# Adding each expert pair's outputs to their tokens on TensorE, in place of storing and fetching them

## What was changed

No output is stored to `y_rows` and none is fetched. For every pair DVE finds the gate of each row (`row_gates`) and writes a matrix of zeros and ones, rows by tokens (`hots`). The gate goes into `gated_out`. ACT copies the outputs to an F32R tile (`high`), DVE subtracts that from them into a second one (`low`), and PE multiplies both by the matrix (`sum_pair`, in the middle of the next pair's second `gate_up`); DVE adds the four results to `h1_tok` (`add_pair`). The last pair still goes through `residual` and `sum_last`, in f32. After it, DVE no longer adds fetched rows.

```diff
+            def row_gates(p, a):
+                ...
+                STT(out=gate_at[:], in0=dest_of[:], scalar=row_no[:, a:a + 1], in1=gate_of[:], op0=ALU.is_equal, op1=ALU.mult,
+                    accum_out=row_gate[:, a:a + 1]).then_inc(gate_found, 1)
+            def hots(p, rows_at):
+                ...
+                for a in range(2):
+                    TS(hot_half[:, a, :], dest_of[:, 0:SEQ], row_no[:, 2 + a:3 + a], None, ALU.is_equal).then_inc(half_hot, 1)
+                for a in range(2):
+                    dve.wait_ge(half_hot, 2 * p + a + 1)
+                    STT(out=hot[:, a, :], in0=dest_of[:, SEQ:], scalar=row_no[:, 2 + a:3 + a], in1=hot_half[:, a, :],
+                        op0=ALU.is_equal, op1=ALU.add).then_inc(hot_rdy, 1)
+            def low(p, a):
+                dve.wait_ge(y_hi_in, 2 * p + a + 1)
+                TT(y_lo[:, a, :], ysb[:, a, :], y_hi[:, a, :].bitcast(F32), ALU.subtract).then_inc(y_lo_in, 1)
+            def add_pair(p):
+                ...
+                for r in range(NQB):
+                    dve.wait_ge(sum_full, NQB * p + r + 1)
+                    TT(halves(h1_tok, r), mid_banks(r), halves(h1_tok, r), ALU.add).then_inc(sum_kept, 1)
...
             def gated_out(p, a):
                 dve.wait_ge(used2[a], 2 * p + 2)
-                if not (isinstance(p, int) and p == 0):
-                    dve.wait_ge(y_stored[a], 32 * p)
-                dve.tensor_tensor(ysb[:, a, :], ps[:, 5 + a, :], gate_row[:], ALU.mult).then_inc(y_done[a], 1)
+                dve.wait_ge(gate_found, 2 * p + a + 1)
+                STT(out=ysb[:, a, :], in0=ps[:, 5 + a, :], scalar=row_gate[:, a:a + 1], in1=gate_row[:], op0=ALU.mult, op1=ALU.mult).then_inc(y_done[a], 1)
...
-            def y_out(p, a):
+            def high(p, a):
                 act.wait_ge(y_done[a], p + 1)
-                for n in range(2):
-                    act.dma_start(y_rows[bass.ds((2 * p + a) * MOE_ROWS + 1, MOE_ROWS), n * SEQ:(n + 1) * SEQ],
-                                  ysb[n * MOE_ROWS:(n + 1) * MOE_ROWS, a, :]).then_inc(y_stored[a], 16)
+                act.activation(y_hi[:, a, :], ysb[:, a, :], ACT.Copy).then_inc(y_hi_in, 1)
...
+            def sum_pair(p):
+                pe.wait_ge(hot_rdy, 2 * p + 2)
+                pe.wait_ge(y_lo_in, 2 * p + 2)
+                for r in range(NQB):
+                    if r >= 2:
+                        pe.wait_ge(sum_kept, NQB * p + r - 1)
+                    for a in range(2):
+                        for y in (y_hi, y_lo):
+                            for n in range(2):
+                                k = slice(n * MOE_ROWS, (n + 1) * MOE_ROWS)
+                                ins = pe.matmul(mid_banks(r)[:, n, :], hot[k, a, r * P:(r + 1) * P], y[k, a, :],
+                                                start=(a == 0 and y is y_hi), stop=(a == 1 and y is y_lo))
+                    ins.then_inc(sum_full, 1)
...
-                gate_up(p, 1)
+                gate_up(p, 1, lambda: sum_pair(p - 1))
                 if not last:
+                    pe.wait_ge(sum_kept, NQB * p - 1)
                     turn_x(p + 1)
+                pe.wait_ge(sum_kept, NQB * p)
...
             for r in range(NQB):
                 dve.wait_ge(sum_rdy, r + 1)
-                dve.wait_ge(rows_back[r], 32)
-                y0, y1, h, v = y_back[0][:, r, :], y_back[1][:, r, :], h1_tok[:, r, :], v_tok[:, r, :]
-                halves = y0.rearrange("p (n d) -> p n d", n=2)
-                step(STT(out=halves, in0=halves, scalar=gate12[:, r:r + 1], in1=sum_banks(r), op0=ALU.mult, op1=ALU.add))
-                STT(out=h, in0=y1, scalar=gate12[:, NQB + r:NQB + r + 1], in1=y0, op0=ALU.mult, op1=ALU.add).then_inc(h2_rdy, 1)
-                dve.wait_ge(h2_rdy, r + 1)
-                step(STT(out=v, in0=h, scalar=1.0, in1=final_row[:], op0=ALU.mult, op1=ALU.mult, accum_out=v_sum[:, r:r + 1]))
+                h = sum_banks(r)
+                if r < 2:
+                    dve.wait_ge(h_squared, r + 1)
+                else:
+                    TT(halves(h1_tok, r), h, halves(h1_tok, r), ALU.add).then_inc(h2_rdy, 1)
+                    dve.wait_ge(h2_rdy, r - 1)
+                    h = halves(h1_tok, r)
+                step(STT(out=halves(v_tok, r), in0=h, scalar=1.0, in1=final_row[:].rearrange("p (n d) -> p n d", n=2), op0=ALU.mult, op1=ALU.mult,
+                         accum_out=v_sum[:, r:r + 1]))
```

More of the change, by code:

```diff
@@ L270, in build @@
         tixI = at("tixI", 157, [P, 2 * NQB], I32)
-        destI = at("destI", 157.125, [P, 2 * NQB], I32)
         tokI = at("tokI", 157.25, [P, NQB], I32)
@@ L287, in build @@
         ysb = at("ysb", 128, [P, 2, SEQ])
-        y_back = [at("y_back0", 0, [P, NQB, D]), at("y_back1", 132, [P, NQB, D])]
+        dest_of, gate_of = at("dest_of", 132, [P, 2 * SEQ]), at("gate_of", 136, [P, 2 * SEQ])
+        gate_at, hot_half = at("gate_at", 144, [P, 2 * SEQ]), at("hot_half", 148, [P, 2, SEQ])
+        y_hi, y_lo = at("y_hi", 152, [P, 2, SEQ], F32R), at("y_lo", 172, [P, 2, SEQ], F32R)
+        v_squares = at("v_squares", 0, [P, NQB, D])
         v_tok = at("v_tok", 96, [P, NQB, D])
[L290 to L294, removed]
+        hot = at("hot", 140, [P, 2, SEQ], F32R)
+        row_no, row_gate = lam_prod[:, 0:4], lam_prod[:, 4:6]
         h1_tok = at("h1_tok", 16, [P, NQB, D])
@@ L340, in build @@
         u_rows = nc.dram_tensor("u_rows", (SEQ, D), F32, kind="Internal").ap()
-        y_rows = nc.dram_tensor("y_rows", (2 * MOE_ALL * MOE_ROWS + 1, D), F32, kind="Internal").ap()
         ps = ctx.enter_context(nc.psum_tensor("ps", [P, 8, SEQ], F32))
@@ L377, in build @@
         sil_done, hid_done, ht_full, ht_done = (sem(n) for n in ("sil_done", "hid_done", "ht_full", "ht_done"))
-        y_done, y_stored = [sem(f"y_done{a}") for a in range(2)], [sem(f"y_stored{a}") for a in range(2)]
-        rows_back = [sem(f"rows_back{r}") for r in range(NQB)]
+        y_done, y_hi_in, y_lo_in = [sem(f"y_done{a}") for a in range(2)], sem("y_hi_in"), sem("y_lo_in")
+        h_squared = sem("h_squared")
         h1_turned, h1_kept, row_in, h2_rdy, v_mean, v_squared, v_scale, v_rdy, v_rest_rdy, v_turned, x_rdy = (sem(n) for n in (
             "h1_turned", "h1_kept", "row_in", "h2_rdy", "v_mean", "v_squared", "v_scale", "v_rdy", "v_rest_rdy", "v_turned", "x_rdy"))
-        zero_in, hot_made, hot_turned, hot_kept, sum_rdy = (sem(n) for n in ("zero_in", "hot_made", "hot_turned", "hot_kept", "sum_rdy"))
+        spread_in, spread_kept, gate_found, row_next = (sem(n) for n in ("spread_in", "spread_kept", "gate_found", "row_next"))
+        half_hot, hot_rdy, sum_full, sum_kept, sum_rdy = (sem(n) for n in ("half_hot", "hot_rdy", "sum_full", "sum_kept", "sum_rdy"))
         lam_in, lam_sum, lam_exp = (sem(n) for n in ("lam_in", "lam_sum", "lam_exp"))
@@ L738, in sum_banks, with halves, mid_banks @@
             return ps[:, first:second + 1:second - first, :]
+        def halves(t, r):
+            return t[:, r, :].rearrange("p (n d) -> p n d", n=2)
+        def mid_banks(r):
+            return ps[:, 0:2, :] if r % 2 == 0 else ps[:, 4:8:3, :]
         A_ATT = A_ROWS = RC + 2 * RC + KVC + 4 + 1 + 1 + RC + 1 + 2 * DC + HEADS + HEADS + 2 * NQB + HEADS
@@ L1528, in _ @@
                         sp.wait_ge(used2[0], 2 * MOE_PAIRS)
-                    if l == 0 and s == 2:
-                        for r in range(NQB):
-                            sp.wait_ge(rows_back[r], 32)
                     sp.wait_ge(w_used, g - SLOTS + 1)
@@ L1547, in _ @@
             pool.dma_start(table.rearrange("(p b) o -> p (b o)", p=P), none[:]).then_inc(table_clear, 16)
-            pool.memset(row_zero[:], 0.0).then_inc(pool_step, 1)
-            pool.wait_ge(pool_step, 2)
-            pool.dma_start(y_rows[0:1, :].rearrange("o (p j) -> (o p) j", p=P), row_zero[:]).then_inc(zero_in, 16)
             pool.dma_start(browS, brow).then_inc(brow_in, 16)
@@ L1561, in gather @@
                                         bounds_check=SEQ - 1, oob_is_err=False).then_inc(xs_in, 16)
+            pool.wait_ge(h1_rdy, DC)
+            pool.memset(xs[:], 0.0).then_inc(pool_step, 1)
+            pool.wait_ge(pool_step, 2)
             pool.wait_ge(ids1_rdy, 1)
@@ L1575, in _ @@
             pool.wait_ge(ids_in, 16)
[L1577 to L1588, removed]
             pool.dma_start(final_row[:], frow.partition_broadcast(P)).then_inc(row_in, 16)
@@ L1597, in _ @@
                     gather(p, ids[:, p:p + 1])
-                rows_in(MOE_ALL)
-            with pool.Else():
-                rows_in(MOE_PAIRS)
             pool.wait_ge(v_scale, 1)
@@ L1800, in pair_act @@
                 if not (isinstance(p, int) and p == 0):
-                    y_out(p - 1, 1)
+                    high(p - 1, 1)
                 silu(p, 1)
                 if not last:
-                    y_out(p, 0)
+                    high(p, 0)
             for p in range(2):
                 pair_act(p)
```

(192 more changed lines are left out.)

## The program it belongs to

```
# first_block, its end
u2 = modulate(h, norm2_g[l], sh2, sc2)
h = h + g2[:, None, :] * hier_moe(u2, ...)      # tokens x 1024
return rmsnorm(h, final_g)

# hier_moe, for each block of rows that went to one expert e
hid = silu(xb @ w1[e]) * (xb @ w3[e])           # 1024 -> 512
ys  = hid @ w2[e]                               # 512 -> 1024
out = segment_sum(ys * row_gate[:, None], row_tok, num_segments=T)

# second_block, its start
x = layer_norm(x, ln_in_g, ln_in_b)             # then two layers
```

## Where the time went without the edit

| | before |
|---|---|
| time, median of 3 runs | 3213.43 us (3212.62 to 3213.49) |
| profiled execution, its own time | 3215.44 us |
| its span | 3213.6 us |
| PE busy | 3028.8 us (94%) |
| DVE, ACT, POOL busy | 1459.0, 985.9, 972.3 us |
| mean DMA rate over the span | 143 GB/s |
| chain that ended last | PE 77%, DMA 12%, DVE 7%, ACT 2% |
| stores of `y_rows` | 60 of 128 KB, median 6.6 us to landing |

### Profiler output for the unedited kernel

The page is one execution under the profiler, slowest core; times in us unless marked ns, Lnnn a source line. Parts: engine busy times, 40 slices in busy tenths (PEclk is TensorE's granted clock), DMA queues, the critical chain, the costliest instruction groups (busy, mean ns, idle before and its releaser), DMA issues.

```text
span 3213.6 us, 33430 instructions
## 1 busy us (share of the span) xinstructions
PE 3028.8 (94%) x13340; PEld 2075.4 (65%) x13340; DVE 1459.0 (45%) x2527; ACT 985.9 (31%) x1399; POOL 972.3 (30%) x430
## 2 busy tenths in 40 slices
PE   7999999987777889999999999999999999999998
PEld 5777656732222257776755788887786765678886
DVE  4698856421111244545557522221645465742223
ACT  3653233200000044334353322123424444332212
POOL 3243104110000034323212544446442321344433
PEclk9999999999999999999999999999999999999999
DMA  6236212599999942121211222222121121122221
GB/s 256 79 121 247 104 53 92 206 393 426 426 426 426 422 156 76 66 79 53 87 45 53 79 93 104 92 96 98 63 79 66 63 82 40 66 79 98 100 92 53
DMA packets 70801, 460.58 MB, mean 143 GB/s; under 512 B 9646, under 2 KB 9934, under 8 KB 18432
## 3 DMA queue, kind: packets, MB, share of 16 engines
q1 hardware_dynamic: 60336, 436.31, 35.2%
q0 software_dynamic: 4944, 12.30, 1.1%
q10 hardware_dynamic: 5376, 9.97, 0.8%
HBM read 450.19 MB, written 12.08 MB: 144 GB/s over the span
## 4 chain that ended last, share of the span: by engine, by line
PE 77%; DMA 12%; DVE 7%; ACT 2%; issue 1%; SPq 0%; POOL 0%; DVEq 0%; ACTq 0%; POOLq 0%
PE ps L452 16%; PE ps L454 15%; PE ps L453 15%; DMA mring<-w 11%; PE ps L778 3%; PE ps L757 2%; PE ps L759 2%; PE ps L758 2%; PE ps L2412 2%; PE ps L441 2%; PE ps L945 2%; PE ps L2498 2%; PE ps L792 1%; PE ps L1051 1%; PE ps L1010 1%
## 5 line engine op out<-in xcount | busy, mean ns | idle before, releaser
L511 POOL TENSOR_TENSOR w_lo<-wring,w_hi 128x2048 fp32r<-128x2048 f32 (+1 forms) x282 | 845.3, 3015 | 1600.3 <-ACT w_hi L501 1600.2
L452 PE MATMUL ps<-x_hi,w_hi 128*128 128x512 f32 (+1 forms) x1480 | 587.2, 397 | 9.7 <-ACT ckv L1724 4.3
L454 PE MATMUL ps<-x_hi,w_lo 128*128 128x512 f32 (+1 forms) x1480 | 577.9, 390 | 0.0
L453 PE MATMUL ps<-xf_lo,w_hi 128*128 128x512 f32 x1080 | 421.8, 391 | 0.0
L501 ACT ACTIVATE w_hi<-wring 128x2048 fp32r<-128x2048 f32 x176 | 336.0, 1911 | 276.3 <-PE ps L452 249.4
L452 PEld LDWEIGHTS ps<-x_hi,w_hi 128*128 128x128 f32 (+1 forms) x1480 | 278.2, 188 | 81.2 <-issue 7.8
L454 PEld LDWEIGHTS ps<-x_hi,w_lo 128*128 128x128 f32 (+1 forms) x1480 | 278.2, 188 | 59.2
L2498 PE MATMUL ps<-mring,xT__97 128*64 128x512 f32 x512 | 240.6, 600 | 52.8 <-DMA mring<-w 46.8
L2499 PE MATMUL ps<-mring,xT__97 128*64 128x512 f32 x512 | 240.7, 601 | 0.0
L453 PEld LDWEIGHTS ps<-xf_lo,w_hi 128*128 128x128 f32 x1080 | 203.8, 189 | 41.6
L1426 DVE TENSOR_TENSOR g_f<-ps,g_f 128x512 f32<-128x512 f32 x44 | 30.4, 692 | 361.9 <-PE ps L454 350.0
(11 more groups left out here) (552 smaller groups left out, 5479.4 us busy)
## 6 DMA issues: line engine op xcount, KB each, us to landing
mring<-w SPq DMA_DIRECT2D x192, 1024.0 KB, 27.6
wring<-wlayers SPq DMA_DIRECT2D x148, 1024.0 KB, 4.7
wring<-wfirst SPq DMA_DIRECT2D x44, 1024.0 KB, 4.8
mods<-wrest SPq DMA_DIRECT2D x16, 1024.0 KB, 4.8
y_rows<-ysb ACTq DMA_DIRECT2D x60, 128.0 KB, 6.6
wmodS<-wmod SPq DMA_DIRECT2D x3, 2048.0 KB, 17.7
rp<-rpb POOLq DMA_DIRECT2D x16, 192.0 KB, 2.7
hT<-xT SPq DMA_DIRECT2D x1, 2048.0 KB, 8.9
```

Of the source, the lines that this page charges most:

```text
L452: said(pe.matmul(bank, wh[:, 0:m], hi[:, k, :], start=(k == 0), stop=False))
L453: pe.matmul(bank, wh[:, 0:m], lo[:, k, :], start=False, stop=False)
L454: ins = pe.matmul(bank, wl[:, 0:m], hi[:, k, :], start=False, stop=(k == nk - 1))
L511: ins = pool.tensor_tensor(w_lo[:, home(slot), o:o + n], wring[:, home(slot), o:o + n], w_hi[:, q % HI_SLOTS, o:o + n].bitcast(F32), ALU.s ...
```

## Measured

Change in run time: +0.35%.

| | before | after |
|---|---|---|
| time, median of 7 runs each | 3214.36 us | 3225.93 us |
| lowest to highest | 3212.62 to 3219.15 us | 3223.85 to 3231.84 us |
| ratio, 95% interval | | 1.0035 (1.0024 to 1.0047) |
| span of the profiled execution | 3213.6 us | 3222.0 us |
| its own time | 3215.44 us | 3223.85 us |

The change makes the kernel slower by about 0.35%, 11.6 us.

A forecast was written before the change was run, and what follows sets the result against it. Transfers bound the expert stage before, PE after: 28 + 12 + 5 - 8 = 37 us, with DVE and PE waits about 42, so 3256 us, slower, with 8 chances in 10 between 3230 and 3295 us.

The forecast's parts named there:

- the expert stage is bound by the weights' transfers at 31.39 us a pair: Expert stage before the change: one long wait for weights from pair to pair, 31.39 us, DMA share 1.01 at 426 GB/s.
- PE alone needs 26 to 27.5 us: Expert stage before the change: PE busy 24.7 us a pair plus two waits of about 1.4 us, leaving 4 to 5 us slack.
- without the stores the transfers would allow about 30.2 us: Expert stage: the stores that go are some 4% beside the weights, so DMA alone would run a pair in about 30.2 us.
- the sums make PE the bound: Expert stage after the change: with 32 more F32R matmuls a pair, PE binds, not DMA, at about 33.5 us a pair.
- the sums at 6.9 us a pair: Sums on PE in each pair: row halves side by side, 16 x 0.43 = 6.9 us.
- 0.43 us for an F32R matmul of 512 columns: Rate taken for the sums' matmuls on PE, from the row of L1011 in the profile before: 0.43 us each.
- a pair at 33.5 us: Steady pairs of the expert stage: PE's work, the sum and perhaps 0.5 us for starting, draining and banks, about 33.5 us.
- the first two pairs at 12 us: Start of the expert stage, already at PE's pace: some 12 us more for pair 1's sum and spreading rows and gates.
- the last `gate_up` at 5 us: End of the expert stage: the last `gate_up` adds some 5 us.
- 23 us after the last `down` to become about 15 us: Last `down` to last square: fetch and two DVE operations per token block go, 23 us become about 15, counted as -8.
- some 5 us for waits between DVE and PE in the new hand-over: New hand-over between DVE and PE: some waits raise the summed loss from 37 us to about 42.
- +28: 13 steady pairs of the expert stage: PE's slower pace adds some 28 us.

## Review

### Why the prediction was right in its direction and wrong in its size

The main cause of the outcome: the change exchanges traffic on a path that bound for work on the engine that had little room beside it. Taking the stores and the fetch out of the kernel before, with the waits on them, and nothing else, brought 3192.7 us, 21.6 us less than its 3214.3. The sums on PE gave that back and more: with them, and DVE's additions of their results, left out of the changed kernel it took 3194.5 us, 31.4 us less than the 3225.9 with them. -21.6 and +31.4 make +9.8 of the 11.6 us that were measured. The rest of the change (gates, zero-one matrices, high and low parts, and the spreading of row numbers and gates over all partitions in the first pair) makes the 1.8 us that remain; it is counted here without the sums, where transfers still bind.

The steps of the prediction, one by one:

- It said that the expert stage is bound by the weights' transfers at 31.39 us a pair, that PE alone needs 26 to 27.5 us, and that without the stores the transfers would allow about 30.2 us. Right: without the sums PE ran at 26.0 us a pair as long as weights lay ready, and without the stores the transfers ran at 30.2 us.
- It said that the sums make PE the bound. Right: after the change the chain over a pair has no wait for weights, 80% of it is PE and the rest hand-overs with DVE and ACT, and doing each sum as one product in f32 made the sum 2.29 us longer and the pace 2.29 us slower, 30.90 to 33.19 us.
- It sized the sums at 6.9 us a pair, by 0.43 us for an F32R matmul of 512 columns, and a pair at 33.5 us. This is the term that failed. The step took 0.23 us, the sum 3.7 us (4.78 us with starting, draining and a wait), and the pair 30.90 us. The 2.6 us a pair over 13 pairs are 34 us, somewhat more than the whole miss: 3256 forecast, 3226 measured. The kernel with its sums in f32 is a test of this: there a sum took 7.07 us, close to the 6.9 that were forecast, and the pair took 33.19 us and the kernel 3262.5 us, beside 33.5 and 3256 in the forecast.

The 0.43 us was read from a row at the lower clock. It stood at 1161.28 in the trace of the kernel before, a moment after PE had been idle for 3.01 us. The timeline from there, the same lines a few us later (rows of other engines left out), and the windows around both (stretch, busy time of the engines, granted clock of PE, DMA share, GB/s):

```profile
1160.49 0.80 PE L1010 MATMUL ps<-w_hi,x_hi 128*128 128x512 f32 x1 [3.01 <-DVE xa_lo L2296]
...
1161.51 0.63 PE L1012 MATMUL ps<-w_hi,xa_lo 128*128 128x512 f32 x1
...
1161.93 0.63 PE L1010 MATMUL ps<-w_hi,x_hi 128*128 128x512 f32 x1
...
1169.90 0.39 PE L1011 MATMUL ps<-w_lo,x_hi 128*128 128x512 f32 x1
...
1170.13 0.39 PE L1012 MATMUL ps<-w_hi,xa_lo 128*128 128x512 f32 x1
...
1170.36 0.39 PE L1010 MATMUL ps<-w_hi,x_hi 128*128 128x512 f32 x1
```

```profile
1159.50:1164.50 5.00, 4.01 (x10) 3.15 (x11) 4.89 (x9) 5.00 (x9) 0.00 (x0) 0.54 0.41 136
1168.00:1173.00 5.00, 5.00 (x23) 4.07 (x23) 2.83 (x11) 2.02 (x2) 1.23 (x1) 1.00 0.00 0
```

At a granted clock of 0.54, so mostly at 1.2 GHz, the starts lie 0.43 us apart (1161.51 to 1161.93); at 1.00, at 2.4 GHz, they lie 0.23 us apart. The Trainium skill says of this in "TensorE: Matmul & The Clock Gate", section "What's actually happening", that the throttled state is the default and activity releases it; the trace agrees: the granted clock is 0.54 right after the idle time and 1.00 in the window from 1168. The trap is that an f32 matmul at the full clock also shows steps of 0.43 us: it leaves two records, and the starts of records lie 0.43 us apart (in `gate_up` before the change from 648.26 to 648.69). So 0.43 can pass for the rate of the stage. Nor does the duration of one record tell the rate: it is 0.39 us at the full clock, while the next one starts after 0.23 us.

- It priced the first two pairs at 12 us and the last `gate_up` at 5 us. In the traces they lost 18.2 us and 4.9 us. The first was too low although it had a sum of 6.9 us in it, and pair 1's sum took 4.9. In the trace the spreading holds DVE up, DVE holds PE up for 4.06 us in the first pair, and PE came back at the lower clock (granted 0.89 in the 30 us from 640, and 1.00 before the change); with the spreading left out 9.4 of the 18.2 us were gone. In the time of whole executions this part is not settled: with the spreading left out the stage was 8.2 us shorter in the trace, but the median only 1.3 us less.
- It expected 23 us after the last `down` to become about 15 us, a gain of 8. Right: from the start of the last `down` to the close of the norm 29.6 us became 20.1 us, a gain of 9.5 us.
- It added some 5 us for waits between DVE and PE in the new hand-over. In the traces they are no term of their own: the wait for a bank is within the 4.78 us of the sum, and 26.0 and 4.78 us make 30.8 of the 30.90.

Put into the prediction's own sum, the 13 pairs measured -1.2 us where it had +28; with +18.2, +4.9 and -9.5 that is +12.4 us, close to the measured 11.6 (the two executions that were traced differ by 8.4 us as a whole). The structure of the sum held, and one duration in it was read at the lower clock.

That the direction came true is in part luck. With 2.6 us less for each sum, the prediction's own terms would have given 30.9 us a pair, 0.5 us under the 31.39 of before: -6 us over 13 pairs, some 9 for the first two pairs, 5 for the last `gate_up` and -8 at the end. By this estimate that is about level, or 5 us slower with its allowance for hand-overs. In the traces it came out slower because the start lost 18.2 us and not 9, and because the 13 pairs before took 31.0 us each in the mean (402.9 us), not 31.39: in that trace PE first waited for weights at 709.50, 23 us into that stretch.

Why a pace of 30.90 us, only 0.7 us above what the transfers allow, costs more than 13 x 0.7 us: the weights of the first pair are asked for before the stage begins, as the row of those transfers in the trace after the change shows (count, issue time min/median/max in ns, first and last start):

```profile
L1494 SPq DMA_DIRECT2D mring<-w x12: 327/380/960, 567.2 to 614.8; - x12
```

With transfers as the bound PE uses up that lead at 26.0 us a pair, and losses at the start are mostly absorbed: the changed kernel without its sums took 60.3 us from the first `gate_up` to `down(1, 0)`, the kernel before without its traffic 49.3 us, and over the 13 pairs the first took 375.3 us and the second 384.1. With PE as the bound the lead is never used. Over the 13 pairs the changed kernel took 401.7 us with the sums and 375.3 us without them. That every us lost at the start then stays lost is what the traces say: with the spreading left out the start was 9.4 us shorter and the pace the same 30.9 us. The timed runs (1.3 us less in the median) don't settle it.

### What to carry to other kernels

Before work moves from transfers to an engine, compare that engine's undisturbed pace with the pace of the transfers over the whole stage, lead at the start included; here PE had 26.0 us a pair, its waits for DVE and ACT included, the transfers allowed 30.2, and a sum of 4.8 us was enough to go past them and use up the gain of the removed stores. Read a rate from the distance between two starts, in a stretch whose granted clock is 1.00, and look at the clock of the window before a row is carried to another stage. A DMA share of 1.00 isn't a proof that transfers bind: look for the wait in the chain, and at how long a transfer takes to land (27.6 us where they bound, 9.0 us where they didn't).

### What the runs showed of the hardware that was not expected

F32R, the type of the high and low parts, is far cheaper than f32 on the same shapes, though both are four bytes wide. Two matmuls of 64 rows and 512 columns, one on each half of the rows, start together every 0.23 us in F32R, and in f32 the same pair takes about 0.88 us (8 pairs make up a sum in f32, in 963.24 - 956.17 = 7.07 us). So the high and low parts, two products, cost about half of one product in f32: 16 steps of 0.23 us, 3.7 us, beside 7.07. The Trainium skill says in "FP8 and Floating Point Precision", section "TensorE Precision Notes", that true FP32 takes four passes; the ratio here, 0.88 to 0.23, is 3.8.

The DMA share of a window (60 us from 940) stayed at 1.00 while the rate fell from 426 to 413 GB/s and the transfers no longer bound. With the sums in f32 it still read 0.99, at 394 GB/s.
